# Output projection of the mixer row tile by row tile, with the first MLP's pre-norm factor moved into the eps of its post-norm

**Trace summary.** The page is one execution under the profiler, slowest core; times in us unless marked ns, Lnnn a source line. Parts: engine busy times, 40 slices in busy tenths (PEclk is TensorE's granted clock), DMA queues, the critical chain, the costliest instruction groups (busy, mean ns, idle before and its releaser), DMA issues.

```text
span 1394.3 us, 16631 instructions
## 1 busy us (share of the span) xinstructions
PE 1323.0 (95%) x6816; PEld 1060.8 (76%) x6816; DVE 833.6 (60%) x1150; ACT 547.3 (39%) x733; POOL 25.3 (2%) x60
## 2 busy tenths in 40 slices
PE   7999879999899999999999999999989989799998
PEld 6777668888677787877777777787867666688887
DVE  5666566668664455663534343445776777667777
ACT  5463344464421222432221213123465664455542
POOL 0000000000000000000000000000021110000000
PEclk9999989999999999999999999999999999899999
DMA  8527365545645522355363535412122231345441
GB/s 337 193 105 262 123 279 194 190 160 182 235 157 211 205 96 92 121 210 213 128 231 124 220 143 192 170 46 80 49 88 76 76 122 61 121 175 188 181 180 61
DMA packets 24359, 218.79 MB, mean 157 GB/s; under 512 B 3168, under 2 KB 8288, under 8 KB 11360
## 3 DMA queue, kind: packets, MB, share of 16 engines
q1 hardware_dynamic: 22432, 212.21, 41.2%
q0 software_dynamic: 864, 3.15, 0.7%
q10 hardware_dynamic: 992, 2.44, 0.5%
HBM read 216.74 MB, written 1.05 MB: 156 GB/s over the span
## 4 chain that ended last, share of the span: by engine, by line
PE 72%; DVE 13%; ACT 6%; issue 4%; DMA 3%; POOL 0%; SPq 0%; DVEq 0%; ACTq 0%
PE bank L556 18%; PE bank L557 18%; PE bank L558 18%; PE bank L568 7%; DVE w_lo L1652 5%; PE bank L569 3%; PE mod_ps L605 3%; ACT w_hi L1143 3%; PE turned L584 2%; PE bank L988 2%; DVE scaled L1693 2%; DMA raw<-in_w_in 1%; DVE gated L2026 1%; DVE h L1933 1%; DMA raw<-in_w_branch 1%
## 5 line engine op out<-in xcount | busy, mean ns | idle before, releaser
L1652 DVE TENSOR_TENSOR w_lo<-raw,w_hi 128x2048 fp32r<-128x2048 f32 (+5 forms) x166 | 333.9, 2051 | 84.2 <-ACT w_hi L1143 84.1
L1143 ACT ACTIVATE w_hi<-raw 128x2048 fp32r<-128x2048 f32 (+5 forms) x166 | 276.6, 1713 | 205.4 <-PE bank L558 163.7
L556 PE MATMUL bank<-act_parts,w_hi 128*128 128x512 f32 (+1 forms) x600 | 225.1, 375 | 1.8 <-DVE act_parts L1677 1.8
L568 PE MATMUL bank<-act_parts,w_hi 128*128 128x512 f32 x608 | 217.9, 402 | 6.7 <-DVE act_parts L1677 4.2
L557 PE MATMUL bank<-act_parts,w_hi 128*128 128x512 f32 (+1 forms) x600 | 221.8, 370 | 0.0
L558 PE MATMUL bank<-act_parts,w_lo 128*128 128x512 f32 (+1 forms) x600 | 221.6, 369 | 0.0
L569 PE MATMUL bank<-act_parts,w_lo 128*128 128x256 f32 x608 | 172.1, 283 | 0.0
L556 PE MATMUL bank<-w_hi,h_hi 128*128 128x512 f32 x392 | 155.2, 396 | 7.0 <-DVE h_lo L1948 3.6
L557 PE MATMUL bank<-w_lo,h_hi 128*128 128x512 f32 x392 | 153.4, 391 | 0.0
L558 PE MATMUL bank<-w_hi,h_lo 128*128 128x512 f32 x392 | 153.2, 391 | 0.0
L568 PEld LDWEIGHTS bank<-act_parts,w_hi 128*128 128x128 f32 x608 | 116.3, 191 | 35.4 <-DVE act_parts L1677 4.6
(11 more groups left out here) (265 smaller groups left out, 1656.6 us busy)
## 6 DMA issues: line engine op xcount, KB each, us to landing
raw<-in_ffn SPq DMA_DIRECT2D x35, 2048.0 KB, 8.0
raw<-in_mlp SPq DMA_DIRECT2D x24, 2048.0 KB, 7.8
raw<-in_mod_gate SPq DMA_DIRECT2D x7, 2048.0 KB, 7.9
raw<-in_conv_in SPq DMA_DIRECT2D x8, 1536.0 KB, 7.6
raw<-in_w_gates SPq DMA_DIRECT2D x4, 2048.0 KB, 8.3
raw<-in_w_branch SPq DMA_DIRECT2D x4, 2048.0 KB, 8.0
raw<-in_mla_q SPq DMA_DIRECT2D x4, 1152.0 KB, 5.1
raw<-in_w_out SPq DMA_DIRECT2D x2, 2048.0 KB, 8.1
```

What stands on the lines that cost most here:

```text
L556: te.matmul(dst, sh, mh, start=(j == 0), stop=False)
L568: te.matmul(b[:, :].rearrange("p (a t) -> p a t", a=2), sh, act_parts[:, :, 0, j, :], start=(j == 0), stop=False)
L1143: act.activation(w_hi[:, s, part], raw[:, at % 2, part], ACT.Copy).then_inc(hi_ready, 1)
L1652: ve.tensor_tensor(w_lo[:, s, part], raw[:, at % 2, part], w_hi[:, s, part].bitcast(f32), ALU.subtract).then_inc(lo_ready, 1)
```

**Timings so far.**

| what | value |
|---|---|
| median of three runs (lowest to highest) | 1395.79 us (1394.5 to 1400.51) |
| the profiled execution's own time | 1396.13 us |
| its span in the profile | 1394.3 us |
| mean granted TensorE clock | 0.984 |
| PE (TensorE matmul) busy | 1323.0 us, 95% of the span |
| DVE (VectorE) busy | 833.6 us, 60% |
| ACT (ScalarE) busy | 547.3 us, 39% |
| read from HBM | 216.74 MB, 156 GB/s over the span |
| share of PE in the chain that ended last | 72% (DVE 13%, ACT 6%, DMA 3%) |

**Reference program.**

```python
merged = (g_pool * jnp.einsum('bsc,cd->bsd', y_pool, w_branch_pool[l])
          + g_attn * jnp.einsum('bsc,cd->bsd', y_attn, w_branch_attn[l]))
mix = jnp.einsum('bsd,de->bse', merged, w_out[l])
x = x + _rmsnorm(mix, g_mix_post[l])
h2 = _rmsnorm(x, g_mlp_pre[l])
ff = jnp.einsum('bsf,fd->bsd',
                jnp.square(jax.nn.relu(jnp.einsum('bsd,df->bsf', h2, w_up[l]))), w_down[l])
x = x + _rmsnorm(ff, g_mlp_post[l])
...
# second block, layer 0: the modulation vectors, of which the kernel forms shift and scale here
sh1, sc1, g1, sh2, sc2, g2 = jnp.split((silu_c @ mod_w[i] + mod_b[i])[:, None, :], 6, axis=-1)
```

**Modification.** The two branches go row tile by row tile once their chunks are there, and the output projection runs as (half 0, t = 0), (half 1, t = 0), (half 0, t = 1), (half 1, t = 1), with the two w_out chunks in both w_hi/w_lo buffers at once. The squares of the post-norm are taken by ScalarE from the PSUM banks, half by half; VectorE multiplies by the post-norm's gain as it reads the bank. The rows of x are turned without the pre-norm factor r = 1/sqrt(m), m = mean(x*x) + eps. As relu squared gives ff / r^2 for rows without it, the post-norm of the MLP gets eps * m^2 in the place of eps. The first up chunk (`first_up`) holds four banks at once: high weights by the rows of t = 0 for all four, one modulation product, the turn of t = 1, high weights by the rows of t = 1, then the low weights. Of the four modulation chunks one is multiplied there, one after the second up chunk of the first turn, and two in the second turn; the stream's order follows.

```diff
-    out += [weight("w_branch", 0), mod("w_branch", 1), weight("w_branch", 2), mod("w_branch", 3), weight("w_out", 0), weight("w_out", 1)]
-    out += [mod("mod_scale", 0), weight("mlp", 0), mod("mod_scale", 1)] + [weight("mlp", j) for j in (2, 4, 5)]
-    for i in range(1, 4):
+    out += [weight("w_branch", 0), weight("w_branch", 2), weight("w_out", 0), weight("w_out", 1)]
+    out += [weight("mlp", 0), mod("w_branch", 1), weight("mlp", 2), weight("mlp", 4), mod("w_branch", 3), weight("mlp", 5)]
+    out += [weight("mlp", 6), mod("mod_scale", 0), weight("mlp", 8), weight("mlp", 10), mod("mod_scale", 1), weight("mlp", 11)]
+    for i in range(2, 4):
...
 # TensorE
-            mod_product(0, 4)
             te.wait_ge(pool_lo, 2)
-            branch(ypool_hi, ypool_lo)
...
-            mod_product(1, 4)
-            te.wait_ge(tr_read, n.at("tr"))
-            branch(yattn_hi, yattn_lo)
-            for half in range(2):
-                for t in range(NT):
-                    te.wait_ge(merged_ready, 2 * half + t + 1)
-                    turn([proj[:, t, G0 + (4 * half + j) * P:G0 + (4 * half + j + 1) * P] for j in range(4)])
-            te.wait_ge(tr_read, n.at("tr"))
-            rows_chunk()
-            rows_chunk()
-
-            mod_product(2, 4)
-            turn_rows(0)
-            mod_product(3, 4)
-            turn_rows(1)
+            def turn_merged(half, t):
+                te.wait_ge(merged_ready, 2 * t + half + 1)
+                turn([proj[:, t, G0 + (4 * half + j) * P:G0 + (4 * half + j + 1) * P] for j in range(4)])
+                return n.n["tr"]
+            def mix_unit(s, t, merged, second=None):
+                b = unit()
+                product(b[:, :], [(act_rows(t, k), weights(s, k * COLS, (k + 1) * COLS)) for k in range(KT)], second=second,
+                        pauses={0: [(tr_read, merged[0])], 4: [(tr_read, merged[1])]}).then_inc(gemm_done, 1)
...
+            for cb, t in ((0, 0), (1, 0), (0, 1)):
+                branch_unit(s, yattn_hi, yattn_lo, cb, t)
+            first_half = turn_merged(0, 0)
+            branch_unit(s, yattn_hi, yattn_lo, 1, 1)
+            s_mix0 = chunk()
+            merged_rows = [(first_half, turn_merged(1, 0))]
+            mix_unit(s_mix0, 0, merged_rows[0], 4)
+            merged_rows.append((turn_merged(0, 1), turn_merged(1, 1)))
+            s_mix1 = chunk()
+            mix_unit(s_mix1, 0, merged_rows[0], 4)
+            mix_unit(s_mix0, 1, merged_rows[1])
+            def turn_x(t):
+                for half in range(2):
+                    te.wait_ge(x_half_ready, 2 * t + half + 1)
+                    turn([x[:, t, (4 * half + j) * P:(4 * half + j + 1) * P] for j in range(4)])
+            turn_x(0)
+            mix_unit(s_mix1, 1, merged_rows[1])
+            def first_up():
+                c = n.step("chunk")
+                s = (c - 1) % 2
+                units = []
+                def tokens(t):
+                    before = n.n["norm"]
+                    n.step("norm", 2)
+                    for f in range(4):
+                        if t == 0:
+                            units.append(unit())
+                        for j in range(KT):
+                            if f == 0 and j in (0, 4):
+                                te.wait_ge(norm_ready, before + 1 + j // 4)
+                                te.wait_ge(hi_ready, 2 * c - 1 + j // 4)
+                            te.matmul(units[f][:, :].rearrange("p (a t) -> p a t", a=2)[:, :, t * P:(t + 1) * P],
+                                      w_hi[:, s, j * COLS + f * P:j * COLS + (f + 1) * P], act_parts[:, :, 0, j, t * P:(t + 1) * P],
+                                      start=(t == j == 0), stop=False)
+                tokens(0)
+                mod_product(0, 4)
+                turn_x(1)
+                tokens(1)
+                for f in range(4):
+                    for j in range(KT):
+                        if f == 0 and j in (0, 4):
+                            te.wait_ge(lo_ready, 2 * c - 1 + j // 4)
+                        last = te.matmul(units[f][:, 0:SEQ], w_lo[:, s, j * COLS + f * P:j * COLS + (f + 1) * P], act_hi[:, 0, j, :],
+                                         start=False, stop=(j == KT - 1))
+                    last.then_inc(gemm_done, 1)
...
             def mlp_turn(i):
-                up(i == 0)
+                if i:
+                    if i == 1:
+                        mod_product(2, 4)
+                    up()
+                else:
+                    first_up()
                 up()
+                if i < 2:
+                    mod_product(2 * i + 1, 4)
 # ScalarE
+            def mixed_square(cb, t):
+                act.wait_ge(gemm_done, n.step("unit"))
+                act.wait_ge(ss_done, n.at("ss"))
+                at = SS + t if cb else HALF_SS + t
+                act.activation(diff[:, 2 * cb:2 * cb + 2, :].rearrange("p a b -> p (a b)"), bank[(n.n["unit"] - 1) % 4][:, :], ACT.Square,
+                               accum_out=stat[:, at:at + 1]).then_inc(mix_squared, 1)
+                act.wait_ge(mix_squared, n.step("mixed"))
...
+            mixed_square(0, 0)
+            mixed_square(1, 0)
+            mixed_root(0)
+            high(0, 0)
+            mixed_square(0, 1)
+            split()
+            mixed_square(1, 1)
+            mixed_root(1)
+            high(0, 1)
+            for t in range(NT):
+                act.wait_ge(x_half_ready, 2 * t + 2)
+                act.activation(xn[:, t, :], x[:, t, :], ACT.Square, accum_out=stat[:, FF_SS + t:FF_SS + t + 1]).then_inc(x_squared, 1)
 # VectorE
+            def mixed_added(t):
+                recips([t])
+                ve.wait_ge(rstd_ready, n.at("rstd"))
+                ve.wait_ge(gemm_read, n.at("unit"))
+                for half in range(2):
+                    part = slice(half * COLS, (half + 1) * COLS)
+                    ve.scalar_tensor_tensor(x[:, t, part], proj[:, t, part], stat[:, RS + t:RS + t + 1], x[:, t, part],
+                                                   ALU.mult, ALU.add).then_inc(x_half_ready, 1)
+            mixed_rows(0, 0)
+            mixed_rows(1, 0)
+            mixed_added(0)
+            scaled_rows(gained("g_mlp", 0))
+            mixed_rows(0, 1)
             split()
...
             mixed_rows(1, 1)
+            mixed_added(1)
             scaled_rows(gained("g_mlp", 1))
+            ve.wait_ge(x_squared, NT)
+            means = stat[:, FF_MS:FF_MS + NT]
+            chained(ve.tensor_scalar(means, stat[:, FF_SS:FF_SS + NT], 1.0 / D, EPS, ALU.mult, ALU.add))
+            ve.scalar_tensor_tensor(stat[:, FF_EPS:FF_EPS + NT], means, EPS, means, ALU.mult, ALU.mult).then_inc(ff_eps_ready, 1)
```

More of the change, by code:

```diff
@@ L95 @@
 WEIGHTS = len(WEIGHT_AT)
-X_UPDATES = 16
+X_UPDATES = 14
 FIRST_QUARTERS = [(j * CHUNK // 4, (j + 1) * CHUNK // 4) for j in range(4)]
@@ L284, in build @@
     MX, NSINK, EPSC, UNREAD = 112, 120, 128, 132
+    HALF_SS, HALF_MS, FF_SS, FF_MS, FF_EPS = 134, 136, 138, 140, 142
     GQ = 0
@@ L343, in build @@
     merged_ready = S("merged_ready")
+    mix_squared = S("mix_squared")
+    half_mean = S("half_mean")
+    x_half_ready = S("x_half_ready")
+    x_squared = S("x_squared")
+    ff_eps_ready = S("ff_eps_ready")
     h_ready = S("h_ready")
@@ L446, in _ @@
             gate_bias(0, (0, 1))
-            pool.wait_ge(x_ready, 8)
+            pool.wait_ge(x_ready, 6)
             gate_bias(1, (0, 1))
-            pool.wait_ge(x_ready, 12)
+            pool.wait_ge(x_ready, 10)
             gate_bias(2, (0,))
@@ L724, in _, with branch_unit @@
             attend(4)
-            def branch(hi, lo):
-                s = chunk()
-                for cb in range(2):
-                    for t in range(NT):
[L730 to L733, removed]
-            mod_product(0, 4)
+            def branch_unit(s, hi, lo, cb, t):
+                b = unit()
+                product(b[:, :], [((hi[:, k, t * P:(t + 1) * P], lo[:, k, t * P:(t + 1) * P]),
+                                   weights(s, (4 * cb + k) * COLS, (4 * cb + k + 1) * COLS)) for k in range(4)],
+                        second=0 if cb == 1 and t == 0 else None).then_inc(gemm_done, 1)
+            def turn_merged(half, t):
[3 more added lines that the diff above has]
+            def mix_unit(s, t, merged, second=None):
+                b = unit()
+                product(b[:, :], [(act_rows(t, k), weights(s, k * COLS, (k + 1) * COLS)) for k in range(KT)], second=second,
+                        pauses={0: [(tr_read, merged[0])], 4: [(tr_read, merged[1])]}).then_inc(gemm_done, 1)
             te.wait_ge(pool_lo, 2)
-            branch(ypool_hi, ypool_lo)
+            s = chunk()
+            branch_unit(s, ypool_hi, ypool_lo, 0, 0)
             te.wait_ge(small_read, n.at("small"))
@@ L750, in _ @@
-            rows_chunk()
-            mod_product(2, 4)
-            turn_rows(0)
-            mod_product(3, 4)
-            turn_rows(1)
-            def up(first=False):
```

(80 more changed lines are left out.)

10 lines of the change are left out of this document (3 added, 7 removed).

**Estimate beforehand.** TensorE was taken to bound the kernel almost everywhere, waiting only at the seam; about 19 us of waits and lost clock there, minus 4 of new waits, gives 15 us net and 1381 us, range 1375 to 1390.

**After the run.** The kernel now needs 1.2% less time.

| what | before | after |
|---|---|---|
| median | 1395.14 us (4 runs, 1390.12 to 1400.51) | 1377.76 us (4 runs, 1377.54 to 1380.47) |
| ratio after / before, 95% interval | | 0.9878, [0.9856, 0.9899] |
| span of the profiled execution | 1394.3 us | 1375.9 us |
| its mean granted clock | 0.984 | 0.991 |

The change makes the kernel 17.4 us faster by the medians, 1.2%, and 18.4 us by the two spans.

What follows compares the result with a forecast made beforehand.

Steps and rivals of the forecast that it cites:

- 19 us as what the seam offered: Seam between mixer and MLP: TensorE's waits and the lower clock behind them, about 19 us that can be had.
- 4 for new waits: First up product and start of the second: two new waits of about 2 us each, taken off the 19 us.
- 13.3 us of old waits: Seam: five TensorE waits, for merged rows' low parts 2.7 and 1.4, normed rows 3.5, modulation chunk 3.3, last split 2.4.
- 6.2 us of low clock: Seam, behind the waits: 2.6 us for turns and a modulation product, 1.8 for the projection, as much for first up.
- 2.6 us for slow turns and a slow modulation product: Seam, after waits: eight turns take 1.89 us instead of 1.03, a modulation product 3.64 instead of 1.92.
- 1.8 for the projection: Output projection: granted clock 0.92 over 22.2 us, thus 1.8 us lost.
- as much again for the first up product: Start of the first up product: lower clock estimated to cost another 1.8 us.
- 2 us after the turn of the second row tile: After the turn of t = 1: gain, high and low part have no product to hide behind, about 2 us.
- 2 us more at the second up product: Second up product waits until VectorE, splitting the next chunk, has read the first of four held banks, about 2 us.
- the MLP had room for them: MLP: DMA has room, and a raw buffer held by a modulation chunk should be free in time.
- the strongest way to a slower kernel: MLP: modulation chunks hold raw buffers, weights land late, PE stands some 5 us at each, 1403 us; slower given 0.04.
- The rival reading: Seam: moving modulation chunks alone brings most of the 17 us, at least 9 us faster than before; no chance given.

**Why the prediction was right, and which of its steps missed.**

**The main cause.** TensorE stood and waited 13.8 us between 110 and 260 us before (five waits of 1.4 to 3.5 us at the seam between mixer and MLP, and one of 0.5 in the MLP), and waits 2.3 us now; the work of that stretch also ran at the lower clock for less of it. At an instruction that both kernels have, in the third turn of the MLP, the changed kernel is 15.6 us ahead: 11.5 us of it are waits that went, and the remaining 4.1 us I put down to work that no longer runs at 1.2 GHz. TensorE's busy time from 110 us to that instruction bears this out: 146.6 us before and 142.9 after for the same products, at a mean granted clock of 0.95 and 0.99. The whole kernel gained 17.4 us (1395.14 to 1377.76, ratio 0.9878, 95% interval 0.9856 to 0.9899).

**The sum.** I had put 19 us as what the seam offered and took off 4 for new waits, 15 net. The trace shows 15.6 for the seam. Term by term: 13.3 us of old waits, measured 13.8; 6.2 us of low clock, about 5.6; 4 us of new costs, 3.8 (1.7 and 0.6 of waits, and 1.5 of products at the lower clock that cover a third wait, told below). The 5.6 are what is left of 15.6 - 13.8 + 3.8, and no run measures them alone. The mechanism and its size were right at the seam; the forecast of 1381 us was 3 us too high for a reason behind it, told last.

**Which part hides what.** Each part was undone by itself in the changed kernel. How late the instruction named above, the common one, came:

| undone | late by | median above the changed kernel |
|---|---|---|
| output projection row tile by row tile | 5.9 us | 7.4 us |
| merged rows of tile 0 turned and copied among the products of tile 1 | 3.2 us | 3.4 us |
| first up product split by row tile over four banks | 3.0 us | 5.2 us |
| modulation chunks in the MLP | 2.4 us | 5.9 us |
| pre-norm factor carried by the eps | 2.0 us | 2.7 us |

The five add up to 16.5 us, against the 15.6 of the whole (for the merged rows I took off 4.5 us that one profiled execution lost ahead of the seam). So the gain belongs to no single part. The largest is the order of the output projection: with column half by column half TensorE waited 3.9 us for the first row tile's rows, as VectorE's 4.5 us split of the next weights lay in the same stretch ahead of them, and 1.5 us for the merged rows of the second. The first column rests on one profile of each kernel. The medians were not taken beside the changed kernel; with the pre-norm factor back they alone settle nothing (four executions of 1379.18 to 1383.49 us, against 1377.54 to 1380.47), and only the waits in the trace show the difference. The first column does not last either: at a later split (581 us in the changed kernel) the five are 4.2, 0.1, 2.9, 0.9 and 0.4 us late, since the changed kernel lost 3.1 us of its lead in between at a granted clock of 0.95, and four of the five lost less. Two parts of the change were not undone alone: the order of the branches' products, and the squares on ScalarE.

**The low clock.** I reckoned 2.6 us for slow turns and a slow modulation product, 1.8 for the projection, and as much again for the first up product, 6.2 in all. Before, the granted clock was 0.83 from 140 to 160 us and 0.87 from 176 to 216, which is 0.17 x 20 + 0.13 x 40 = 8.6 us; part of it is idle time, in which a low clock costs nothing. After, it was 0.89 from 160 to 176, 1.8 us, of which the slowed products show 1.5 (32 matmuls in 5.72 us, where the same ones take 4.21 at full clock in another kernel). The net 4.1 us and these 1.5 give the 5.6 above, 0.6 less than I had. That a new wait could bring a low stretch of its own I had put at nothing; here it is not an addition, as the next paragraph shows.

**The new waits: both steps right in kind, one hidden, one more than I named.** I expected 2 us after the turn of the second row tile, and 1.7 were measured. I expected 2 us more at the second up product, as the first one holds all four banks until VectorE, busy with the next split, has read the first. The changed kernel's trace has no such wait, but the limit is there. After the wait of 1.7 us its 32 high products ran slow, 5.72 us, and TensorE began the second up product at 180.03 us, 0.56 us after VectorE had begun to read the first bank. With the merged rows of both row tiles turned together, the same wait of 1.7 us was followed by full clock: the same 32 products took 4.21 us, and then TensorE waited 1.4 us for that bank. From the 32 products to the second up product it was 9.44 us with the slow products and 9.43 with the wait. So VectorE sets the time there, at a price of 1.4 us and not 2, and the lower clock under it costs nothing. What I did not name is 0.6 us at the other end of the first up product: its fourth bank had to be read by VectorE, behind the split of the first up chunk, of what the last w_out product had left there.

**The modulation chunks.** I said that the MLP had room for them and named the opposite as the strongest way to a slower kernel, up to 1403 us. In the trace TensorE waits for no raw chunk there. But I gave the move itself no value of its own, and missed what it does in the MLP: a product of 1.92 us that depends on nothing stands between the second up and the first down product, where TensorE in the changed kernel otherwise waits 2.2 us for the low parts of the hidden rows (0.5 us in the kernel before). The rival reading, that the gain comes from taking 2 MB chunks away from the weights at the seam, fell: with only the chunks moved the kernel took 1393.92 us, a ratio of 1.0 (0.9983 to 1.0017). The wait of 3.3 us for a modulation chunk was gone, but the one for the normed rows grew from 3.5 to 5.0 us, as the product that had run ahead of it was gone too, and a new one of 1.6 us came ahead of the attention branch. At the common instruction that kernel was 3.3 us ahead of the one before, and by 420 us only 0.2.

**What the forecast lacked.** The seam's lead is not carried through the code behind it, which both kernels share. It fell from 15.6 to 12.5 us between 355 and 420 us, where the same code with the same waits was granted a clock of 1.00 before and 0.95 after. It stood at about 12.3 until 1041 us, and rose to 15.3 by 1061 (granted 0.83 before, 1.00 after) and to 18.4 by 1221, all in the attention of the second block, about 290 us long, which was granted 0.95 before and 0.98 after. One kernel alone differs as much: with the merged rows turned together, three executions took 1380.65 to 1381.13 us at a mean clock of 0.991 and two took 1387.88 and 1388.87 at 0.986. I therefore count what lies beyond the seam, 3.3 us lost and 6.1 gained, as the clock's. The forecast had no term for it, and that the whole gain came out within 3 us of it is in this part luck. Whether the change shifts the later work into a better position for the clock, or whether four executions happened to have it, stays open: no run held the seam fixed and moved the rest. The same holds for the differences between the two columns of the table.

**On the banks.** The squares of the post-norm were moved to ScalarE, which reads the same PSUM bank as VectorE. In the trace the two follow each other: ScalarE's square and its sum took 0.60 and 0.19 us from 149.26, and VectorE's read of that bank began at 150.05. The Trainium skill, "PSUM — Partial Sum Buffer", section "PSUM bank collisions raise a hardware error", says that two engines on one bank and quadrant at the same time give an error, so this order is needed; no run here tried it without. It cost the path nothing: TensorE had other products to run during the first row tile's squares, and during the second's VectorE was still at the split that ended at 164.1 us.

**What to carry to other kernels.**

Where a reduction over a whole row (a norm) stands between two large products, run the first product row tile by row tile, so that one tile's norm, turn and split lie under the next tile's products; here the order of four products, with the turn and the other engines' work that follow it, was worth 5.9 us at the seam. A piece of work without inputs from the path (a modulation product of 1.9 us) is worth something only where TensorE would otherwise wait: moved out of one wait it made that wait longer, and moved into another it covered 2.2 us. Count a seam by one instruction that both kernels have behind it, and follow the lead from there to the end: here the clock in later code first took 3.3 us of it and then gave 6.1, as much as the largest part of the change.

**What the runs showed of the hardware that was not expected.**

- The same wait did not always bring the lower clock. Behind a wait of 1.7 us the same 32 products took 5.72 us in the changed kernel and 4.21 with the merged rows turned together. Behind a wait of 2.1 us in the MLP the granted clock was 1.00 over 6 us in the kernel before (353 to 359 us) and 0.72 at the same place in the changed one (338 to 344).
- The lower level also came without a wait of note: in one execution with the merged rows turned together the granted clock was 0.50 from 92 to 101 us, while TensorE was busy throughout and had waited no longer than 0.8 us at a time in the 10 us before. The changed kernel had the same wait there and was granted 1.00.
- Products at the lower clock cost nothing where another engine set the time: 9.44 us with them, 9.43 with full clock and a wait.
- The mean granted clock of one program differs from execution to execution (0.986 and 0.991), and with it the time by 7 us (1381 and 1388), without any change in the code.
